# Where GpSimd's two subtractions for the memory activations stand in its instruction order

## The chip, the cores and the metric

The kernel runs on all 8 cores of one Trainium2 chip. Each core computes 128 of the 1024 output rows; there is no exchange between cores. The metric is the device time of the slowest core in microseconds (us).

## The reference

One layer of a streaming encoder. After an RMSNorm, one projection feeds three mixers (sparse attention over the top 256 keys, sliding-window attention, a Mamba-2 scan) and three sigmoid gates. The merged result goes through an output projection, then cross-attention to 256 memory rows, then a SwiGLU feed-forward:

```
g = sigmoid(gates).reshape(b, s, 3, d)
merged = g[:, :, 0] * y_dsa + g[:, :, 1] * y_swa + g[:, :, 2] * y_ssm
x = x + merged @ w_out
x = x + memory_cross_attention(rms(x, norm_xa), rms(mem, norm_mem), xa_wq, xa_wkv, q_norm, k_norm, xa_wo)
x = x + swiglu_ffn(rms(x, norm_ffn), w_gate_up, w_down)
```

The change concerns the activations of the memory rows, `rms(mem, norm_mem)`, which are multiplied by `xa_wkv` much later than they are prepared.

## The kernel before, in words

**Two-part products.** Every large product is made from three matmuls on rounded operands: high times high, high times low, low times high. The high part is a copy of the operand rounded by ScalarE, the low part is the remainder, operand minus high part. Weights arrive from device memory as a stream of 200 numbered chunks (128x1024 words each). For each chunk ScalarE rounds (`wH <- wraw`, line 1113), and VectorE (line 1512) or GpSimd (line 564) subtracts (`wL <- wraw, wH`). Until the chunks of swa1, every third chunk belongs to GpSimd. TensorE waits for the remainder (`lo_ready`) before it uses a chunk (`gemm`, line 577). Seven buffers (`wraw`) hold arriving chunks and five hold the split ones; the load of chunk c into `wraw` waits until chunk c-7 has its remainder.

**The stage around the change.** Sparse attention runs over 16 heads, one per iteration u (lines 944 to 976). In an iteration TensorE makes the scores of head u (lines 893, 894), one weight chunk of a gate or of swa0 with the weighted sum of head u-2 in between (lines 577, 914), and turns the probabilities of head u-1 (line 602). Chunk 62 is the first of gate4, 66 of gate5, 70 of swa0, 74 of swa1; iteration u uses chunk 62+u up to u = 11. Where a chunk is the first of its tile (u = 4 and 8), it comes after the turn, because gate4, gate5 and swa0 share bank 1 and ScalarE must have read the one ahead.

**ScalarE's order.** In iteration u it makes the exponentials of head u, copies half of the turned head u-1, and rounds chunk 66+u (chunk 66 is rounded ahead of u = 0). After the chunk of u = 2 and of u = 4 it rounds one half of the memory activations (`mH`, line 1377, which counts up `m_hi`): so half 0 stands behind chunk 68 and half 1 behind chunk 70.

**GpSimd's order.** A loop over all chunks (lines 558 to 564) handles those that are GpSimd's (here 63, 66, 69 and 72), and a dictionary `besides` places other pieces of work ahead of a chunk number: `own_x` at 70, `own_skip` at 78, and `memory_rest` at 66. `memory_rest` waits for `m_hi` of each half and subtracts (`mL`, line 539). GpSimd executes strictly in this order. The low parts `mL` are read by TensorE from line 994 on (`m_lo`), behind dsa1.

Of the kernel before, what the change touches and what calls it, by code (L numbers as in the profile page):

```python
# [15 lines left out]
F32 = mybir.dt.float32  # L16
F32R = mybir.dt.float32r
ALU = mybir.AluOpType
# [25 lines left out]
MT = N_MEM // P  # L44
# [32 lines left out]
def stream_plan():  # L77


    chunks, tiles = [], {}  # L80

    def tile(name, weight, c0, n, k0=0, k1=KT):
        kn = WORDS // n
        tiles[name] = (len(chunks), (k1 - k0) // kn, n, kn)
        for k in range(k0, k1, kn):
            chunks.append((weight, k, kn, c0, n))

    tiles["ctx"] = (0, KT // CTX_K, CTX, CTX_K)
    for k in range(0, KT, CTX_K):
        chunks.append(("ctx", k, CTX_K, 0, CTX))  # L90
    tile("iq", "w_in", C_IQ, 512)
    tile("skv", "w_in", C_SK, 256)
    for i in range(2):
        tile(f"dq{i}", "w_in", C_Q + 512 * i, 512)
    for j in XBC_ORDER:
        tile(f"xbc{j}", "w_in", C_XBC + P * j, P)
    for i in range(2):
        tile(f"z{i}", "w_in", C_Z + 512 * i, 512)
    for i in range(2):
        tile(f"sq{i}", "w_in", C_SQ + 512 * i, 512)  # L100

    def gates(*numbers):
        for i in numbers:
            tile(f"gate{i}", "w_in", C_G + 512 * i, 512)

    def pair(name, weight):
        for i in range(2):
            tile(f"{name}{i}", weight, 512 * i, 512)

    gates(2, 3, 0, 1, 4, 5)  # L110
    pair("swa", "w_br_swa")
    pair("dsa", "w_br_dsa")
    tile("mem0", "xa_wkv", 0, 512)
    pair("ssm", "w_br_ssm")
    tile("mem1", "xa_wkv", 512, 512)
    pair("out", "w_out")
    tile("mem2", "xa_wkv", 1024, 512)
    pair("xq", "xa_wq")
    tile("mem3", "xa_wkv", 1536, 512)
    pair("xo", "xa_wo")  # L120

    def gate_up(c):
        n = min(512, DFF - 512 * c)
        tile(f"g{c}", "ffn_w_gate_up", 512 * c, n)
        tile(f"u{c}", "ffn_w_gate_up", DFF + 512 * c, n)

    def down(c):
        tile(f"dn{c}", "ffn_w_down", 0, D, 4 * c, min(4 * c + 4, FT))

    gate_up(0)  # L130
    for c in range(1, FFC):
        gate_up(c)
        down(c - 1)
    down(FFC - 1)
    return chunks, tiles
# [12 lines left out]
N_RAW, N_SPLIT = 7, 5  # L148
# [17 lines left out]
def build(nc, ap, out):  # L166
    chunks, tiles = stream_plan()
    n_chunks = len(chunks)
    n_ctx = tiles["ctx"][1]

    on_pool = [n == P or (c % 3 == 0 and c < tiles["swa1"][0]) for c, (_, _, _, _, n) in enumerate(chunks)]
    lo_count = [sum(x == on_pool[c] for x in on_pool[:c + 1]) for c in range(n_chunks)]

    ctx = ExitStack()
    with ctx:
        def sem(name):
            return ctx.enter_context(nc.semaphore(name))

        def sb(name, shape, dt=F32, stack=ctx):
            return stack.enter_context(nc.sbuf_tensor(name, shape, dt))  # L180
# [6 lines left out]
        mL = sb("mL", [P, MT, KT, P], F32R)  # L187
# [56 lines left out]
        mH = sb("mH", [P, MT, KT, P], F32R, g2)  # L244
# [10 lines left out]
        mem_g = xkT[:, :, :].rearrange("p k t -> p (k t)").rearrange("p (m d) -> p m d", m=MT)  # L255
# [8 lines left out]
        def banks(b):  # L264
# [21 lines left out]
        m_in, m_ss, m_rs, m_tr, m_g, m_hi, m_lo = (  # L286
            sem(f"m_{x}") for x in ("in", "ss", "rs", "tr", "g", "hi", "lo"))
# [31 lines left out]
        def sm_(c, n=1):  # L319
            return small[:, c:c + n]  # L320
# [4 lines left out]
        def wide(x, shape):  # L325
            return x.unsqueeze(len(shape) - 1).to_broadcast(shape)

        def flat(x):
            return x.rearrange("p a b -> p (a b)")

        def by(x, n):

            return x.rearrange("p (a b) -> p a b", a=n)

        def used_by(name):
            c0, count, _, _ = tiles[name]
            return c0 + count - n_ctx
# [20 lines left out]
        def read_out(eng, *names):  # L358

            for name in names:  # L360
                bank, n = TURN[name]
                eng.wait_ge(free[bank], n + 1)
# [10 lines left out]
        c_sliding, c_sparse = tiles[IN_SLIDING[0]][0], tiles[IN_SPARSE[0]][0]  # L373
# [19 lines left out]
        def parts_of(c):  # L393

            _, k, kn, _, n = chunks[c]
            src = raw_of(c)[0]
            if c < n_ctx:
                return src, flat(cH[:, k:k + kn, :]), flat(cL0[:, k:k + kn, :] if k < KT - 2 else cL1[:, k - KT + 2:k - KT + 2 + kn, :])
            return src, wH[:, slot(c), :], wL[:, slot(c), :]
# [100 lines left out]
        @block.gpsimd  # L500
        def _(pool):
            pool.memset(ident[:, :], 0.0).then_inc(s_const, 1)
            pool.memset(ones[:, :], 1.0).then_inc(s_const, 1)
            pool.memset(cmask[:, :], 0.0).then_inc(s_const, 1)
            pool.wait_ge(s_const, 3)
            pool.affine_select(out=ident[:, :], in_=ident[:, :], compare_op=ALU.not_equal, fill=1.0, base=0,
                               pattern=[[-1, P]], channel_multiplier=1).then_inc(s_const, 1)

            pool.affine_select(out=tri[:, :], in_=ones[:, :], compare_op=ALU.is_ge, fill=0.0, base=0,
                               pattern=[[1, P]], channel_multiplier=-1).then_inc(s_const, 1)  # L510
            pool.affine_select(out=after[:, :], in_=ones[:, :], compare_op=ALU.is_ge, fill=0.0, base=-1,
                               pattern=[[-1, P]], channel_multiplier=1).then_inc(s_const, 1)
            pool.affine_select(out=cmask[:, :], in_=cmask[:, :], compare_op=ALU.is_ge, fill=NEG, base=0,
                               pattern=[[1, P]], channel_multiplier=-1).then_inc(s_const, 1)
            def own_norms():

                read_out(pool, "dq0", "dq1")

                pool.wait_ge(ck_t, 2)
                pool.wait_ge(ix_w, 1)  # L520
                pool.wait_ge(dt_s, 2)
                pool.wait_ge(ik, 3)
                pool.tensor_tensor(acc[:, 0, :], q_tok[:, :], q_tok[:, :], ALU.mult).then_inc(p_sq, 1)
                pool.wait_ge(kv_out, 1)
                kr = kvt[:, :, 0:HD]
                pool.tensor_tensor(by(acc[:, 1, 0:NB * HD], NB), kr, kr, ALU.mult).then_inc(p_sq, 1)

            def own_scaled():

                pool.wait_ge(p_rs, 2)  # L530
                pool.wait_ge(ix_acc, IDX_HEADS + 1)
                for half in range(2):
                    pool.tensor_tensor(by(tmp[:, 0, :], NB)[:, :, half * HD:(half + 1) * HD], kvt[:, :, 0:HD],
                                       wide(sm_(N_K, NB), [P, NB, HD]), ALU.mult).then_inc(p_sc, 1)

            def memory_rest():
                for m in range(MT):
                    pool.wait_ge(m_hi, m + 1)
                    pool.tensor_tensor(flat(mL[:, m, :, :]), mem_g[:, m, :], flat(mH[:, m, :, :]).bitcast(F32), ALU.subtract)\
                        .then_inc(m_lo, 1)  # L540

            def x_by_head(dst, row):
                return pool.tensor_tensor(by(dst, HEADS), by(xtok, HEADS), wide(row, [P, HEADS, HD]), ALU.mult)

            def own_x():

                pool.wait_ge(masked, 3)
                x_by_head(xdt[:, :], dts[:, 0, OWN, :]).then_inc(d_x, 1)

            def own_skip():  # L550

                pool.wait_ge(a_s, HEADS)
                x_by_head(skip, rowp[:, R_SKIP:R_SKIP + HEADS]).then_inc(d_skip, 1)


            besides = {tiles[f"xbc{XBC_ORDER[2]}"][0]: own_norms, tiles[f"xbc{XBC_ORDER[4]}"][0]: own_scaled,
                       tiles["swa0"][0]: own_x, tiles["dsa0"][0]: own_skip, tiles["gate5"][0]: memory_rest}
            for c in range(n_chunks):
                if c in besides:
                    besides[c]()  # L560
                if on_pool[c]:
                    src, hi, lo = parts_of(c)
                    pool.wait_ge(w_hi, c + 1)
                    pool.tensor_tensor(lo, src, hi.bitcast(F32), ALU.subtract).then_inc(w_lo_p, 1)  # L564
# [1534 lines left out]
```

## Time and profile before

| | us |
|---|---|
| median of 3 runs (662.05 to 731.95) | 662.36 |
| the profiled execution | 662.37 |
| its span, slowest core (core 5) | 660.6 |
| spans of the cores | 654.5 to 660.6 |
| TensorE busy | 603.0 (91%) |
| VectorE busy | 512.5 (78%) |
| ScalarE busy | 374.4 (57%) |
| GpSimd busy | 94.1 (14%) |

The profiled execution's own time is its span and 1.8 us around it. TensorE is busy in nine tenths of the span, and its matmuls are pipelined, so the idle pieces and their releasers say more than the share.

### The profile page before, as it was taken

To read this page: it belongs to the slowest core of one execution; us is meant where nothing else is said; L and a number is where in the kernel's file an instruction comes from. 1 tells how busy PE (TensorE), PEld (TensorE's weight loads), DVE (VectorE), ACT (ScalarE), POOL (GpSimd) and SP (SyncE) were. 2 spreads that over 40 slices of the span, in tenths; PEclk is the share of its full clock that TensorE was granted. 3 is DMA by queue.
4 is the path that set the end of the run, shared out by engine and by line. 5 is a ranking of instruction groups with operands and counts; after the bars stand their busy time and mean duration, and the time that the engine had idled before them with its cause. 6 is when DMAs were issued, how large, how long until landed. Compare 5 with 4: busy or idle time off the path is not lost.

```text
span 660.6 us, 8300 instructions; the slowest of 8 cores (654.5 to 660.6 us)
## 1 busy us (share of the span) xinstructions
PE 603.0 (91%) x3167; PEld 508.5 (77%) x3167; DVE 512.5 (78%) x603; ACT 374.4 (57%) x522; POOL 94.1 (14%) x52
## 2 busy tenths in 40 slices
PE   7989999999999996659878999989989989999996
PEld 7989988888888884449666888778867767788884
DVE  3686779999999778787842575798898848899983
ACT  5765664342222377538662654667575636988881
POOL 2011375112110124212024101000000000000000
PEclk8999999999999999889997999979999999999998
DMA  8853662101101187565304331367989857999960
GB/s 246 286 151 118 184 197 66 64 32 63 35 33 33 62 264 244 151 204 161 96 0 138 118 96 34 118 197 232 325 267 337 285 146 242 336 338 312 338 219 32
DMA packets 31704, 112.29 MB, mean 170 GB/s; under 512 B 3760, under 2 KB 4144, under 8 KB 31664
## 3 DMA queue, kind: packets, MB, share of 16 engines
q1 hardware_dynamic: 31664, 111.76, 53.5%
q8 instruction: 25, 0.41, 0.3%
q14 instruction: 15, 0.12, 0.1%
HBM read 111.22 MB, written 0.52 MB: 169 GB/s over the span
## 4 chain that ended last, share of the span: by engine, by line
PE 76%; DVE 14%; ACT 4%; issue 3%; DMA 2%; POOL 1%; SPq 0%; DVEq 0%; ACTq 0%
PE ps L577 24%; PE ps L602 6%; PE ps L756 6%; PE ps L758 6%; PE ps L757 6%; DVE wL L1512 5%; PE ps L914 4%; PE ps L830 2%; PE ps L832 2%; PE ps L831 2%; DMA kvt<-in_x_win 2%; PE ps L780 2%; PE ps L1084 2%; PE ps L1086 2%; PE ps L1085 2%
## 5 line engine op out<-in xcount | busy, mean ns | idle before, releaser
L1113 ACT ACTIVATE wH<-wraw 128x1024 fp32r<-128x1024 f32 x151 | 156.2, 1054 | 36.5 <-PE ps L577 24.4
L1512 DVE TENSOR_TENSOR wL<-wraw,wH 128x1024 fp32r<-128x1024 f32 x120 | 154.6, 1317 | 18.4 <-ACT wH L1113 15.5
L564 POOL TENSOR_TENSOR wL<-wraw,wH 128x1024 fp32r<-128x1024 f32 x31 | 75.8, 2448 | 227.8 <-ACT wH L1113 227.8
L577 PE MATMUL ps<-wH,a0H 128*128 128x512 f32 x128 | 55.1, 430 | 26.1 <-DVE wL L1512 15.7
L756 PE MATMUL ps<-uH,wH 128*128 128x512 f32 x160 | 64.2, 401 | 0.6 <-DVE sc L1627 0.6
L757 PE MATMUL ps<-uL,wH 128*128 128x512 f32 x160 | 63.2, 395 | 0.0
L758 PE MATMUL ps<-uH,wL 128*128 128x512 f32 x160 | 63.2, 395 | 0.0
L577 PE MATMUL ps<-wH,a1H 128*128 128x512 f32 (+1 forms) x144 | 56.5, 392 | 1.8 <-ACT xv L1442 0.8
L1512 DVE TENSOR_TENSOR wL<-wffn,wH 128x1024 fp32r<-128x1024 f32 x45 | 52.8, 1221 | 5.6 <-ACT wH L1113 4.5
L577 PE MATMUL ps<-wH,a1L 128*128 128x512 f32 (+1 forms) x144 | 55.4, 384 | 0.0
L577 PE MATMUL ps<-wL,a1H 128*128 128x512 f32 (+1 forms) x144 | 55.1, 383 | 0.0
L577 PE MATMUL ps<-wL,a0H 128*128 128x512 f32 x128 | 53.9, 421 | 0.0
L577 PE MATMUL ps<-wH,a0L 128*128 128x512 f32 x128 | 53.2, 416 | 0.0
L577 PEld LDWEIGHTS ps<-wH,a0H 128*128 128x128 f32 x128 | 25.4, 198 | 34.1 <-issue 18.3
L1113 ACT ACTIVATE wH<-wffn 128x1024 fp32r<-128x1024 f32 x45 | 46.5, 1058 | 8.2 <-PE ps L577 4.9
L1668 DVE SCALAR_TENSOR_TENSOR acc<-ps,pcol,acc 128x1023 f32<-128x1023 f32 (+5 forms) x36 | 41.3, 1146 | 6.3 <-ACT acc L1215 5.4
L914 PEld LDWEIGHTS ps<-kvt,pT 128*128 128x128 f32 x256 | 37.8, 193 | 9.6 <-ACT pT L1353 5.8
L1652 DVE MAX8 small<-sc 128x8 f32<-128x1024 f32 x32 | 39.2, 1225 | 0.7
L914 PE MATMUL ps<-kvt,pT 128*128 128x64 f32 x256 | 36.1, 266 | 3.6 <-ACT pT L1353 2.1
L1648 DVE MATCH_REPLACE8 sc<-small,sc 128x1024 f32<-128x1024 f32 x32 | 38.7, 1210 | 0.0
L1346 ACT ACTIVATE tmp<-tmp,small 128x1024 f32<-128x1024 f32 x16 | 19.9, 1241 | 32.5 <-DVE small L1827 32.5
L756 PEld LDWEIGHTS ps<-uH,wH 128*128 128x128 f32 x160 | 30.0, 188 | 8.0 <-DVE sc L1627 1.0
(299 smaller groups left out, 1268.5 us busy)
## 6 DMA issues: line engine op xcount, KB each, us to landing
wraw<-in_wstream SPq DMA_DIRECT2D x151, 512.0 KB, 6.0
wffn<-in_wstream SPq DMA_DIRECT2D x45, 512.0 KB, 12.7
xin<-in_x_win SPq DMA_DIRECT2D x4, 512.0 KB, 9.5
wraw<-in_wstream SPq DMA_DIRECT2D x4, 344.0 KB, 9.8
kvt<-in_x_win SPq DMA_DIRECT2D x2, 512.0 KB, 9.8
sc<-in_x_win SPq DMA_DIRECT2D x2, 512.0 KB, 8.9
xv<-in_mem SPq DMA_DIRECT2D x2, 512.0 KB, 8.7
sc<-in_bar SPq DMA_DIRECT2D x1, 512.0 KB, 4.2
```

What stands on the lines that cost most here:

```text
L564: pool.tensor_tensor(lo, src, hi.bitcast(F32), ALU.subtract).then_inc(w_lo_p, 1)
L577: done = mm(*args, **kwargs)
L602: last = turn(dst[:, k * P:(k + 1) * P], src[:, k * P:(k + 1) * P], ident[:, :])
L756: mm(dst, w, uH[:, b0:b1, k, :], start=(k == 0), stop=False)
L757: mm(dst, w, uL[:, b0:b1, k, :], start=False, stop=False)
L758: last = mm(dst, wl, uH[:, b0:b1, k, :], start=False, stop=(k == KT - 1))
L914: ins = mm(ps[:, bank_no(f"dv{half}"), o:o + HD], pT[:, u % 2, b * P:(b + 1) * P], kvt[:, b, HD:2 * HD], start=(b == 0), stop=(b == NB - 1))
L1113: act.activation(hi, src, ACT.Copy).then_inc(w_hi, 1)
L1512: dve.tensor_tensor(lo, src, hi.bitcast(F32), ALU.subtract).then_inc(w_lo_d, 1)
L1648: dve.match_replace(out=sc[:, :], in_to_replace=sm_(M8, 8), in_values=sc[:, :], imm_value=TAKEN).then_inc(tk_rep, 1)
L1652: dve.max(sm_(M8, 8), sc[:, :]).then_inc(tk_max, 1)
L1668: dve.scalar_tensor_tensor(out=acc[:, t % 2, a + back:S], in0=conv_out(t)[:, 0:S - a - back], scalar=col(CW + tap * XC + j), in1=acc[:, t ...
```

## The change

`memory_rest` now handles one half instead of both, and `besides` places the two calls separately. `c_sparse` is 62 and `N_SPLIT` is 5, so half 0 stands ahead of chunk 69 and half 1 ahead of chunk 71. Nothing else is changed: the same instructions are executed on every engine, with the same operands and the same waits.

```diff
-            def memory_rest():
-                for m in range(MT):
-                    pool.wait_ge(m_hi, m + 1)
-                    pool.tensor_tensor(flat(mL[:, m, :, :]), mem_g[:, m, :], flat(mH[:, m, :, :]).bitcast(F32), ALU.subtract)\
-                        .then_inc(m_lo, 1)
+            def memory_rest(m):
+                pool.wait_ge(m_hi, m + 1)
+                pool.tensor_tensor(flat(mL[:, m, :, :]), mem_g[:, m, :], flat(mH[:, m, :, :]).bitcast(F32), ALU.subtract)\
+                    .then_inc(m_lo, 1)
...
             besides = {tiles[f"xbc{XBC_ORDER[2]}"][0]: own_norms, tiles[f"xbc{XBC_ORDER[4]}"][0]: own_scaled,
-                       tiles["swa0"][0]: own_x, tiles["dsa0"][0]: own_skip, tiles["gate5"][0]: memory_rest}
+                       tiles["swa0"][0]: own_x, tiles["dsa0"][0]: own_skip, c_sparse + N_SPLIT + 2: lambda: memory_rest(0), c_sparse + N_SPLIT + 4: lambda: memory_rest(1)}
```

## Rows read from the trace of the kernel before

**Rows 1.** Spans of the cores: us, mean granted TensorE clock.
```profile
core 3: 654.5 us, clock 0.978
...
core 5: 660.6 us, clock 0.976
```

**Rows 2.** Waits of TensorE over the span: total us, times, longest us.
```profile
PE ps L577 <- DVE wL L1512: 15.7, 7, 4.4
PE ps L577 <- POOL wL L564: 9.3, 2, 8.1
```

**Rows 3.** Timeline of TensorE: start us, us, engine, line, operation [idle before].
```profile
333.09 0.48 PE L893 MATMUL ps<-kh,dqs 128*128 128x512 f32 x1
...
338.03 0.48 PE L893 MATMUL ps<-kh,dqs 128*128 128x512 f32 x1
...
340.95 1.04 PE L602 MATMUL ps<-ident,tmp 128*128 128x128 f32 x8
350.12 0.76 PE L577 MATMUL ps<-wH,a0H 128*128 128x512 f32 x1 [8.13 <-POOL wL L564]
...
364.08 0.48 PE L893 MATMUL ps<-kh,dqs 128*128 128x512 f32 x1
...
369.01 0.48 PE L893 MATMUL ps<-kh,dqs 128*128 128x512 f32 x1
...
374.21 0.40 PE L893 MATMUL ps<-kh,dqs 128*128 128x512 f32 x1
```

**Rows 4.** Timeline of GpSimd, the same columns.
```profile
335.94 2.38 POOL L539 TENSOR_TENSOR mL<-xkT,mH 128x1024 fp32r<-128x1024 f32 x1 [22.10 <-ACT mH L1377]
345.35 2.34 POOL L539 TENSOR_TENSOR mL<-xkT,mH 128x1024 fp32r<-128x1024 f32 x1 [7.04 <-ACT mH L1377]
347.64 4.67 POOL L564 TENSOR_TENSOR wL<-wraw,wH 128x1024 fp32r<-128x1024 f32 x2
352.27 1.90 POOL L543 TENSOR_TENSOR bar<-xin,dts 128x1024 f32<-128x1024 f32 x1
```

**Rows 5.** Timeline of ScalarE: chunk 66, chunk 69, gate4 read, the second half.
```profile
318.85 1.05 ACT L1113 ACTIVATE wH<-wraw 128x1024 fp32r<-128x1024 f32 x1
...
338.80 1.05 ACT L1113 ACTIVATE wH<-wraw 128x1024 fp32r<-128x1024 f32 x1
339.75 0.59 ACT L1259 ACTIVATE gates<-ps 128x512 f32<-128x512 f32 x1
...
344.23 1.04 ACT L1377 ACTIVATE mH<-xkT 128x1024 fp32r<-128x1024 f32 x1
```

**Rows 6.** Stretches: length, busy us of PE, PEld, DVE, ACT, POOL, then PEclk, DMA, GB/s.
```profile
342.00:350.00 8.00, 0.00 (x0) 0.00 (x0) 0.69 (x1) 3.27 (x5) 4.66 (x3) 0.73 0.00 0
350.00:356.00 6.00, 5.88 (x16) 4.75 (x16) 1.23 (x2) 0.00 (x0) 4.17 (x2) 0.50 0.72 178
```

**Rows 7.** Timeline of VectorE ahead of and behind its pause.
```profile
338.92 1.22 DVE L1512 TENSOR_TENSOR wL<-wraw,wH 128x1024 fp32r<-128x1024 f32 x1
...
354.77 1.23 DVE L1824 CUSTOM_DVE_ANT_0 tmp<-ps,sc 128x1024 f32<-128x1024 f32 x1 [12.04 <-PE ps L894]
```

**Rows 8.** Timeline near 233 us: one subtraction on each engine.
```profile
232.62 2.40 POOL L564 TENSOR_TENSOR wL<-wraw,wH 128x1024 fp32r<-128x1024 f32 x1 [3.92 <-ACT wH L1113]
...
233.52 2.57 DVE L1512 TENSOR_TENSOR wL<-wraw,wH 128x1024 fp32r<-128x1024 f32 x1 [1.01 <-ACT wH L1113]
```

**Rows 9.** Waits: SyncE's DMA queue over the span; ScalarE of core 7 from 224 us.
```profile
SPq L449 <- POOL wL L564: 165.2, 23, 23.6
...
ACT wH L1113 <- DMA wraw<-in_wstream: 1.4, 3, 0.7
```

**Rows 10.** Stretch behind the next pause, core 5 and core 3, columns as in Rows 6.
```profile
427.00:445.00 18.00, 15.07 (x70) 12.87 (x69) 17.29 (x20) 12.33 (x13) 0.00 (x0) 0.81 0.64 190
...
427.00:445.00 18.00, 17.99 (x88) 15.49 (x89) 17.16 (x19) 11.81 (x17) 0.00 (x0) 0.91 0.68 234
```

## The prediction

> **What bounds the kernel now.** I read four views in this order. The spans of the cores come first: the slowest is core 5 with 660.6 us, whose trace I use, and the fastest is 654.5 us [rows 1]. The profiled execution took 662.37 us, so 1.8 us lie around the span, and it stands 0.01 us above the median of 662.36; the sum below can be read against either.
>
> The waits of TensorE come second. It is busy 91% of the span, so any idle piece with a releaser is worth naming. The largest total is for VectorE's remainders, 15.7 us in 7 pieces; the largest single piece is one wait of 8.1 us for a remainder that GpSimd makes [rows 2]. I asked the same view around 340 us on the other seven cores: each has this piece, with the same 8.1 us. So it is a property of the order, not an accident of one core.
>
> The timeline of TensorE shows the place. Its turn of head 3 starts at 340.95 and takes 1.04, then nothing runs for 8.13 us, until 350.12 [rows 3]. That is iteration 4 of the sparse attention, where chunk 66, the first of gate5, is used behind the turn. In the timeline of GpSimd the cause is plain [rows 4]: it idles 22.10 us for the first half of `mH`, subtracts 2.38, idles another 7.04 for the second half, subtracts 2.34, and only then does chunks 66 and 69 in one piece of 4.67 from 347.64 on. The first of these ends near 349.97, and TensorE starts 0.15 later. Chunk 66 had been rounded by ScalarE at 318.85 + 1.05 = 319.90 [rows 5]. It lay ready for 28 us while GpSimd waited for a rounding that ScalarE does at 344.23, four iterations further on.
>
> The pause costs more than its length. In 342 to 350 us the granted clock has a mean of 0.73, and in 350 to 356 us, with TensorE busy again, it is 0.50, the 1.2 GHz level [rows 6]: it fell while the engine was idle and rose only after it had worked for some microseconds.
>
> **The change part by part.** It removes no instruction and adds none; it reorders five pieces on GpSimd, none of which issues a DMA.
>
> First, chunk 66 is no longer behind the two waits. GpSimd can start it when it is rounded, 319.90, and ends at about 319.90 + 2.4 = 322.3, the duration from the pair (4.67 / 2). TensorE wants it at 341.99, the end of the turn. What is late next? The bank of gate5 is freed when ScalarE has read gate4, 339.75 + 0.59 = 340.34 [rows 5], which is also ahead of 341.99. So the next limit is TensorE's own work, and the whole 8.13 us go.
>
> Second, the subtraction of half 0 stands ahead of chunk 69. Its input is ready when it is now (335.94), it ends at 338.32, and chunk 69, rounded at 338.80 + 1.05 = 339.85, ends near 342.3. TensorE uses it in iteration 7. Third, `own_x` (1.90) then runs from about 342.3 to 344.2 and half 1 from 345.3, when ScalarE has rounded it, to 347.7. Behind it stands chunk 72, rounded in iteration 6, some 20 us ahead of its use in iteration 10. The four pieces after chunk 66 cost nothing: each ends at least 5 us ahead of its reader, and the low parts of the memory are first read behind dsa1, over 80 us later. If that cover were gone, each would cost at most its 1.9 to 2.4 us.
>
> Now the length of the iterations. The undisturbed iteration is the distance of two first score matmuls: 338.03 - 333.09 = 4.94, and 369.01 - 364.08 = 4.93. One in which the chunk comes behind the turn, as in iteration 4, is iteration 8: 374.21 - 369.01 = 5.20 [rows 3]. Iterations 4 to 7 should therefore take 5.20 + 3 x 4.93 = 19.99 us. They take 369.01 - 338.03 = 30.98. The difference is **10.99 us**: 8.13 of wait, and 2.86 for the matmuls at the lower clock. The second term agrees with the clock rows: 5.88 us of busy time at 0.50 are worth about 2.9 at full clock [rows 6].
>
> Do the other engines follow at that pace? VectorE's pause of 12.04 and its work after it were released by TensorE's scores [rows 7]; the loop has run at 4.94 with these same engines before and behind the pause; ScalarE's second rounding of `mH` (344.23 to 345.27) ends before the exponential of head 5 can start, as the scores of head 5 would begin at 338.03 + 5.20 = 343.23 and the reduction needs over 2 us more. So I take the full 10.99. On the other cores the wait is the same and only the clock's term differs a little, so the slowest of eight moves by about as much.
>
> Fourth, SyncE's queue. The load of chunk 73 waits for the remainder of 66: its queue waited 23.6 us in one piece for GpSimd [rows 9]. It will start near 322, and those of 74 to 76 will be spread over the next 20 us where they now come as one burst at 350. In the pause and just before it the DMA share is 0.00 [rows 6], so they collide with nothing, and I cost this at zero. Lower bound of this term: zero, since no engine waits for a DMA here now; upper bound: the largest such wait of any core, 1.4 us in 3 pieces on core 7 [rows 9].
>
> Sum: 662.37 - 10.99 = **651.4 us**, ratio 0.983. A change within 2% (13.2 us) is about what a measurement of this kernel cannot tell from none.
>
> One price has no row in this place: GpSimd's subtraction beside VectorE's, where both engines read two SBUF operands. In the pause they never met. Near 233 us they did: VectorE's subtraction took 2.57 us instead of 1.22, and it ended 1.07 after GpSimd's [rows 8]. So one waits for the other. Lower bound zero, upper bound GpSimd's 2.38 for each meeting. In the new order I find one: GpSimd is ready for chunk 69 at 339.85 and VectorE's piece of 1.22 from 338.92 ends at 340.14 [rows 7]. GpSimd loses 0.3 us with 10 us to spare; I take zero on the path. The Trainium skill (SBUF — State Buffer, Who interferes with whom) says that a VectorE instruction with two SBUF inputs contends with a GpSimd instruction that reads SBUF, and that the second to issue blocks fully. By that rule the trace agrees, and it speaks against moving GpSimd's work out of a pause into a busy stretch; the rival below prices it.
>
> **The rivals.**
>
> *The gain is given back later (8%).* Everything behind iteration 8 starts 11 us earlier. If the feed-forward stage were held by its weight loads, part would be lost there. For it: the DMA share is 0.89 to 0.94 from 450 to 600 us. Against it: ScalarE, first to touch a chunk, waits for a DMA at most 1.4 us on any core behind 224 us [rows 9], and all loads are released by work that moves along. If half is lost: 662.4 - 5.5 = 656.9.
>
> *The clock behind the next pause falls otherwise (27%: 12% more gain, 15% less).* Near 431 us all cores pause again; core 5 then has clock 0.81 over 18 us, core 3 0.91 [rows 10]. In time at half clock these are 0.19 x 18 x 2 = 6.8 and 3.2 us, costing 3.4 and 1.6. Cores differ because their clocks fall and rise at other moments. If the slowest cores were to draw the short stretch, 1.8 us more are gained: 649.6; with a second such stretch, 647.8, beyond 2%. If one long stretch is added: 651.4 + 3.4 = 654.8. Against both: seven of eight cores already have 0.81 there, and the slowest of eight moves little.
>
> *The engines block each other (3%, the slower side).* GpSimd's five pieces, 2.3 + 2.38 + 2.3 + 1.90 + 2.34 = 11.3 us, now run beside VectorE's busy stretches. If each stopped a VectorE instruction on which TensorE waits for its full length, and the clock fell again for 2.9: 651.4 + 11.3 + 2.9 = 665.6, slower by 3.2. It decides from 11 us of blocking on. Against it: VectorE's loop work mostly reads PSUM, not two SBUF operands, and iterations beside GpSimd's first subtraction (335.94) lasted the plain 4.94.
>
> *The edit does not do what it says (2%).* If chunk 66 were still late, by a rank in the dictionary that is not reached in time, the time stays at 662.4. Against: the loop meets 66 with no entry left at that number, and ScalarE's order (68, half 0, 69, 70, half 1, 71) matches the new places.
>
> **How the numbers follow.** The forecast of 651.4 with its near variation gets 60%, the rivals 8, 27, 3 and 2%. The range of 648.4 to 655.0 holds the forecast, the bounds of the unknown terms (0 to 1.4 for the loads, 0 to 2.4 for one meeting) and the clock's cases except the farthest; outside lie the loss of half the gain, the slower side, no effect and a double luck with the clock, together under 20%. Faster by over 2% needs less than 649.1 us: half of the 12% in which the clock gives more, and 4% for scatter of the forecast itself, 10%. Slower by over 2% (above 675.6) needs more than any case gives: 1%. The rest, 89%, lies within 2%.
>
> **What would show each step.** The piece of 8.1 us for GpSimd is gone from TensorE's waits on all cores; GpSimd's chunk 66 stands near 320 us and `mL` twice, near 336 and 345; the first score matmuls of iterations 4 to 8 lie 5.2, 4.9, 4.9 and 4.9 apart; the clock stays 1.00 from 342 to 356; SyncE's wait of 23.6 is gone; everything behind is earlier by 11 us. A new TensorE wait for chunk 69, VectorE subtractions of over 2 us in 320 to 350, or ScalarE waits for DMA behind 450 would make it wrong.

## The result, and the profile after

| | before | after |
|---|---|---|
| runs that the ratio uses, us | 662.05, 662.36 | 653.50, 655.21, 656.32, 656.42 |
| profiled execution, us | 662.37 | 653.50 |
| spans of the cores, us | 654.5 to 660.6 | 646.8 to 651.8 |
| ratio | | 0.9897, 95% interval 0.9854 to 0.9940 |

The changed kernel is faster by 1.0%, some 7 us. The median of its timed runs, 655.77 us, lies above the forecast of 651.4 and outside the range that ended at 655.0. In some executions, of the kernel before as of the others, whole dies run at a lower clock and the time is longer (667 to 732 us above); the ratios leave these out, and where too few others remain no ratio is given.

The waits of TensorE (core 7, the slowest, 300 to 420 us; columns: total us, times, longest) show what went and what came:

```profile
PE ps L913 <- ACT pT L1352: 2.1, 2, 1.6
PE ps L601 <- DVE y_tok L1790: 1.6, 1, 1.6
PE ps L857 <- ACT pT L1315: 1.4, 2, 0.7
```

The piece of 8.1 us for GpSimd [rows 2] is gone, on every core (in the whole span no core waits more than 1.2 us for one of its `wL`). Another wait stands there that the kernel before did not have: 1.6 us for VectorE's `y_tok`. The timeline of GpSimd on the same core (start us, us, operation, idle before) has the new order:

```profile
317.24 2.40 POOL L563 TENSOR_TENSOR wL<-wraw,wH 128x1024 fp32r<-128x1024 f32 x1 [6.14 <-ACT wH L1112]
336.62 2.38 POOL L538 TENSOR_TENSOR mL<-xkT,mH 128x1024 fp32r<-128x1024 f32 x1 [16.98 <-ACT mH L1376]
340.61 2.43 POOL L563 TENSOR_TENSOR wL<-wraw,wH 128x1024 fp32r<-128x1024 f32 x1 [1.61 <-ACT wH L1112]
343.00 1.90 POOL L542 TENSOR_TENSOR bar<-xin,dts 128x1024 f32<-128x1024 f32 x1
346.03 2.37 POOL L538 TENSOR_TENSOR mL<-xkT,mH 128x1024 fp32r<-128x1024 f32 x1 [1.13 <-ACT mH L1376]
```

Chunk 66 now stands 19 us ahead of half 0, where it stood behind both halves [rows 4]. The timeline of TensorE, first score matmul of heads 4, 5, 6, 7 and 8:

```profile
338.71 0.48 PE L892 MATMUL ps<-kh,dqs 128*128 128x512 f32 x1
...
343.90 0.39 PE L892 MATMUL ps<-kh,dqs 128*128 128x512 f32 x1
...
348.76 0.48 PE L892 MATMUL ps<-kh,dqs 128*128 128x512 f32 x1
...
353.70 0.48 PE L892 MATMUL ps<-kh,dqs 128*128 128x512 f32 x1
...
358.63 0.48 PE L892 MATMUL ps<-kh,dqs 128*128 128x512 f32 x1
```

The distances are 5.19, 4.86, 4.94 and 4.93, in all 19.92, where the sum of the prediction had 19.99. Before it was 30.98 [rows 3]. So the term of 10.99 us came out as forecast, to 0.1 us. After the change the stretch takes 19.9 us on all eight cores; before it took 30.9 to 31.1 on seven and 29.6 on core 3. What ate into the gain lies four iterations ahead of it. Two lines of VectorE's timeline around the start of the sparse attention:

```profile
317.30 2.38 DVE L1784 TENSOR_TENSOR small<-small 128x16 f32<-128x16 f32 x1 [1.07 <-ACT small L1326]
319.71 0.25 DVE L1786 RECIPROCAL small<-small 128x16 f32<-128x16 f32 x1
```

An addition of 16 columns takes 2.38 us. It began 0.06 us after GpSimd's subtraction of chunk 66 (317.24) and ended 0.04 after it. In the kernel before, the same instruction (core 5) is this row:

```profile
320.04 0.17 DVE L1785 TENSOR_TENSOR small<-small 128x16 f32<-128x16 f32 x1 [1.07 <-ACT small L1327]
```

It adds the exponentials of the sinks to the sums of the sliding softmax. ScalarE makes these exponentials right behind its rounding of chunk 66 (core 7, changed kernel):

```profile
316.11 1.05 ACT L1112 ACTIVATE wH<-wraw 128x1024 fp32r<-128x1024 f32 x1
317.06 0.21 ACT L1326 ACTIVATE small<-small 128x16 f32<-128x16 f32 x1
```

The first of these releases GpSimd, the second VectorE. Behind the addition stand the reciprocal, the scaling of the sliding output `y_tok`, and TensorE's turn of it, which closes iteration 0:

```profile
321.34 1.09 PE L601 MATMUL ps<-ident,y_tok 128*128 128x128 f32 x8 [1.62 <-DVE y_tok L1790]
```

The 2.2 us of blocking are partly covered by TensorE's own work; 1.62 us of idle time remain. Cores 1, 3, 4 and 7 have this wait. On the other four the clock had already fallen around head 0 (0.50 to 0.55 in 318 to 321 us), so that TensorE's own matmuls took longer and covered the late turn. On core 7 the clock fell behind the wait. The stretches of core 7 (length, then busy us of PE, PEld, DVE, ACT, POOL, then PEclk, DMA, GB/s):

```profile
322.00:329.00 7.00, 5.38 (x31) 4.30 (x30) 6.36 (x13) 4.79 (x8) 0.00 (x0) 1.00 0.41 142
329.00:333.00 4.00, 4.00 (x20) 3.61 (x19) 0.00 (x0) 1.51 (x3) 0.00 (x0) 0.57 0.06 17
...
342.00:350.00 8.00, 8.00 (x52) 7.04 (x50) 3.30 (x7) 6.01 (x9) 5.27 (x3) 1.00 0.38 125
```

In 342 to 350 us the clock is at full level, as forecast (0.73 before, [rows 6]). But a stretch near the 1.2 GHz level now stands at 329 to 333 us, behind two idle pieces of 1.62 us in TensorE's timeline (the new one, and one for the probabilities that was there before).

The distance from head 0's first scores to head 4's collects both effects. The table gives it for every core, from the start times of these matmuls:

| | heads 0 to 4, us, sorted | mean | heads 4 to 8, mean |
|---|---|---|---|
| before | 18.1 (seven cores), 19.5 | 18.3 | 30.9 |
| after | 19.8, 19.8, 19.8, 19.9, 20.5, 21.5, 21.5, 23.1 | 20.7 | 19.9 |

In the mean of the cores heads 4 to 8 gained 10.9 us, and heads 0 to 4 gave back 2.5.

### The profile page after: what moved, and what is told of

Same layout as the page of the kernel before. It is cut to its first block, busy times and chain, and to the rows that moved or that the text cites. A ratio compares the mean times of both kernels' runs of the same rounds, so it can differ in the third digit from the quotient of the medians.

```text
span 651.8 us, 8300 instructions; the slowest of 8 cores (646.8 to 651.8 us)
## 1 busy us (share of the span) xinstructions
PE 605.9 (93%) x3167; PEld 511.1 (78%) x3167; DVE 513.7 (79%) x603; ACT 374.8 (58%) x522; POOL 96.0 (15%) x52
## 4 chain that ended last, share of the span: by engine, by line
PE 78%; DVE 14%; ACT 3%; issue 3%; DMA 1%; POOL 0%; SPq 0%; DVEq 0%; ACTq 0%
PE ps L576 24%; PE ps L601 6%; PE ps L755 6%; PE ps L756 6%; PE ps L757 6%; DVE wL L1511 5%; PE ps L913 4%; PE ps L829 2%; PE ps L831 2%; PE ps L830 2%; PE ps L779 2%; PE ps L1083 2%; PE ps L1085 2%; PE ps L1084 2%; PE ps L621 2%
## 5 line engine op out<-in xcount | busy, mean ns | idle before, releaser
L576 PE MATMUL ps<-wH,a0H 128*128 128x512 f32 x128 | 56.6, 442 | 14.1 <-DVE wL L1511 11.8
L576 PE MATMUL ps<-wL,a0H 128*128 128x512 f32 x128 | 55.3, 432 | 0.0
L576 PE MATMUL ps<-wH,a0L 128*128 128x512 f32 x128 | 54.9, 429 | 0.0
L1651 DVE MAX8 small<-sc 128x8 f32<-128x1024 f32 x32 | 39.2, 1224 | 0.7
L757 PEld LDWEIGHTS ps<-uH,wL 128*128 128x128 f32 x160 | 30.0, 187 | 7.3
```

The costliest lines, as they stand in the source:

```text
L576: done = mm(*args, **kwargs)
L757: last = mm(dst, wl, uH[:, b0:b1, k, :], start=False, stop=(k == KT - 1))
L1651: dve.max(sm_(M8, 8), sc[:, :]).then_inc(tk_max, 1)
```

## The experiments

A "meeting" is here a VectorE instruction that starts while GpSimd executes one. Two theories stood at the start. **A**: the small addition is blocked by GpSimd's chunk 66, holds TensorE back by 1.6 us and lets the clock fall. **B**: the missing part is where the clock happens to fall, whatever GpSimd does. The first four kernels ran on one chip, on which the kernel before has a median of 677.90 us. From 560 to 620 us the mean clock was 0.81 to 0.86 in all four kernels (cores 0 and 4). The changed kernel, core 4:

```profile
560.00:620.00 60.00, 59.39 (x233) 49.17 (x232) 51.16 (x46) 44.47 (x46) 0.00 (x0) 0.81 1.00 333
```

So their ratios are compared with those of the first chip, not their times.

**The addition kept clear of chunk 66 by a wait.**

```
+                if c == c_sparse + 4:
+                    pool.wait_ge(b_fin, 3)
```

> The changed kernel, but GpSimd also waits for VectorE's 128x16 addition of the sliding softmax sums (b_fin at 3) ahead of chunk 66. Theory A (this small addition, 0.17 us with two operands in SBUF, is blocked by GpSimd's subtraction of chunk 66 and holds TensorE back): the addition is back at 0.17 us on all cores, TensorE's wait of 1.6 us for it is gone, the distance from the first scores of head 0 to those of head 4 is 18.1 us again (19.8 to 23.1 in the changed kernel), heads 4 to 8 stay at 19.9, and the time is 1.7 to 3.4 us under the changed kernel's, 650.5 to 653. Theory B (the missing part of the gain is where the clock happens to fall, whatever GpSimd does): the distance stays at 19.8 or more on most cores and the time at about 655.

Measured: ratio 0.9836 (0.9805 to 0.9867), median 666.95 us. The addition takes 0.17 or 0.18 us on all cores, and heads 4 to 8 take 19.9. The ratio rests on two runs, and its interval overlaps that of the changed kernel on this chip (0.9858 to 0.9918, below), so the time alone does not separate the two; the addition and the distances do. Heads 0 to 4 take 18.1 on four cores, and 19.6, 19.7, 20.4 and 20.5 on the others, which have no new wait either and whose clock had fallen around head 0: theory A's 18.1 on all cores was too simple. VectorE and GpSimd on core 2:

```profile
317.99 0.17 DVE L1786 TENSOR_TENSOR small<-small 128x16 f32<-128x16 f32 x1 [1.07 <-ACT small L1328]
...
318.49 1.29 DVE L1792 TENSOR_TENSOR y_tok<-ps,small 128x512 f32<-128x512 f32 x2
```
```profile
318.25 2.41 POOL L565 TENSOR_TENSOR wL<-wraw,wH 128x1024 fp32r<-128x1024 f32 x1 [6.46 <-DVE small L1786]
```

The two scalings of `y_tok` run in the middle of GpSimd's piece and are not blocked: their inputs are one PSUM and one SBUF operand.

**ScalarE's exponential of the sinks ahead of its rounding of chunk 66.**

```
-            act.wait_ge(b_fin, 1)
-            act.activation(sm_(BSNK, HEADS), ...)
...
+                if u == PAIRS:
+                    act.wait_ge(b_fin, 1)
+                    act.activation(sm_(BSNK, HEADS), ...)
                 round_chunks(c_sliding + u + N_SPLIT)
```

> The changed kernel, but ScalarE makes the exponential of the sinks before it rounds chunk 66, not after. Theory A: the small addition comes about 1 us earlier and GpSimd's subtraction starts behind it, so there is no meeting; head 0 to head 4 takes 18.1 us or up to 1 us less, since the addition itself is on the chain; the time is 650 to 653. Theory B: no difference from the changed kernel, 655.

Measured: ratio 0.9823 (0.9780 to 0.9866), median 667.27 us. Heads 0 to 4: 18.1 on four cores, 19.6 to 20.5 on the rest, mean 19.0. The addition ends 0.8 us ahead of GpSimd's start. Theory A again. VectorE and GpSimd on core 0:

```profile
319.78 0.17 DVE L1785 TENSOR_TENSOR small<-small 128x16 f32<-128x16 f32 x1
```
```profile
320.77 2.41 POOL L563 TENSOR_TENSOR wL<-wraw,wH 128x1024 fp32r<-128x1024 f32 x1 [6.25 <-ACT wH L1112]
```

**Chunk 66 by VectorE, the order of the kernel before otherwise.**

```
-... or (c % 3 == 0 and c < tiles["swa1"][0]) ...
+... or (c % 3 == 0 and c < tiles["swa1"][0] and c != tiles["gate5"][0]) ...
```

> The kernel before, with one thing changed: chunk 66 is subtracted by VectorE, and both halves of the memory stay where they stood in GpSimd's order. Theory A: TensorE's wait of 8.1 us is gone, and so is the meeting, since GpSimd does nothing near the small addition; head 0 to 4 takes 18.1 us (VectorE idles 4 us in iteration 1, which covers 1.2 us more), heads 4 to 8 take 19.9, the time is 650.5 to 653. Chunk 69 is then ready near 350, ahead of its use at 353. Theory B: as the changed kernel, 655. If the pause was not due to chunk 66's place in GpSimd's order, it stays and the time is 662.

Measured: ratio 0.9862 (0.9844 to 0.9880), median 668.24 us. The pause is gone although both halves stand where they stood, so the pause was chunk 66's place behind them. Heads 0 to 4 take 18.1 on five cores and 18.8 in the mean; heads 4 to 8 take 20.2, 0.3 more than in the others, for a reason that no run isolates. Here the two engines meet later, behind the second half. VectorE and GpSimd on core 1:

```profile
348.63 2.18 DVE L1512 TENSOR_TENSOR wL<-wraw,wH 128x1024 fp32r<-128x1024 f32 x1
```
```profile
347.35 2.38 POOL L564 TENSOR_TENSOR wL<-wraw,wH 128x1024 fp32r<-128x1024 f32 x1
349.69 2.88 POOL L543 TENSOR_TENSOR bar<-xin,dts 128x1024 f32<-128x1024 f32 x1
```

VectorE's subtraction took 2.18 us instead of 1.22, beginning inside GpSimd's chunk 69, and GpSimd's `own_x`, which began inside that subtraction, 2.88 instead of 1.90. So the price falls on either engine, whichever comes second.

**The changed kernel beside them.**

> The changed kernel as it is, beside the others on the same chip. Theory A: head 0 to head 4 takes 19.8 to 23.1 us on every core, the small addition 2.3 us, the time 655 (653.5 to 656.5). Theory B: head 0 to head 4 varies from core to core between 18.1 and 23.

Measured: ratio 0.9888 (0.9858 to 0.9918), median 669.71 us; the first chip had 0.9897. The addition takes 2.34 to 2.38 us on all eight cores, heads 0 to 4 take 19.8, 19.9, 21.5 and five times 23.1. The blocking of the addition does not vary, while the clock's part does. Theory A explains the floor: no core is under 19.8, where each of the three kernels above has four or five cores at 18.1. The spread above the floor is the clock's, as theory B has it, but not "whatever GpSimd does": how often it comes with the meeting and without is counted further down, under the step that failed.

For the other kernels no ratio could be given. Their verdicts rest on the stretch from head 0 to head 8 alone.

**Chunk 66 in four pieces.**

```
+                    if c == c_sparse + 4:
+                        for q in range(3):
+                            a = slice(q * 256, (q + 1) * 256)
+                            pool.tensor_tensor(lo[:, a], src[:, a], hi[:, a].bitcast(F32), ALU.subtract)
+                        a = slice(768, 1024)
+                        pool.tensor_tensor(lo[:, a], src[:, a], hi[:, a].bitcast(F32), ALU.subtract).then_inc(w_lo_p, 1)
+                        continue
```

> The changed kernel, but GpSimd subtracts chunk 66 as four pieces of 128x256, one behind the other, in place of one of 128x1024. Theory A1 (VectorE's small addition is blocked until the one GpSimd instruction in progress ends): the addition takes at most one piece, 0.4 to 0.8 us instead of 2.35, which the 0.6 us that its chain has to spare covers; TensorE's wait of 1.6 us is gone and the time is near that of the kernel with the added wait, ratio 0.983 to the kernel before. Theory A2 (blocked until GpSimd has no work left): the addition still takes 2 us or more and the ratio stays at 0.989.

Measured: the addition takes 0.70 to 0.71 us on all cores, which decides for A1: the block lasts until the GpSimd instruction in progress ends, not until GpSimd has no more work. Core 3, VectorE and then GpSimd:

```profile
317.89 0.71 DVE L1791 TENSOR_TENSOR small<-small 128x16 f32<-128x16 f32 x1 [1.07 <-ACT small L1333]
```
```profile
317.83 2.13 POOL L566 TENSOR_TENSOR wL<-wraw,wH 128x256 fp32r<-128x256 f32 x3 [6.15 <-ACT wH L1119]
319.92 0.74 POOL L568 TENSOR_TENSOR wL<-wraw,wH 128x256 fp32r<-128x256 f32 x1
```

GpSimd pays for it: the four pieces take 2.83 us together instead of 2.40. TensorE's wait for `y_tok` is gone. Heads 0 to 4 take 18.2 or 18.3 on four cores and 19.5 to 21.5 on the rest. The expected ratio stays untested.

**One tensor operand instead of two.**

```
-            dve.tensor_tensor(sm_(BSUM, HEADS), sm_(BSUM, HEADS), sm_(BSNK, HEADS), ALU.add)
+            dve.tensor_scalar(sm_(BSUM, HEADS), sm_(BSUM, HEADS), 1.0, None, ALU.add)
```

> The changed kernel, but the small addition has one tensor operand: the sums plus the constant 1.0 instead of plus the sinks' exponentials (so the sinks are left out of the result). Same place, same size, same overlap with GpSimd's chunk 66. If what blocks is the second SBUF operand, it takes 0.2 us and TensorE's wait of 1.6 us is gone. If any VectorE instruction between SBUF and SBUF is blocked, or one in the fast mode of the 128x1024 TENSOR_SCALAR that takes 0.69 us, it still takes 2.3 us.

Measured: 2.33 to 2.38 us on all cores, so the second operand is not what matters alone. (The result of this kernel is not that of the reference, as the sinks are missing from the sums; the same holds for the next one.) Core 7:

```profile
319.16 2.38 DVE L1784 TENSOR_SCALAR small<-small 128x16 f32<-128x16 f32 x1 [1.07 <-ACT small L1326]
```

**A reciprocal in its place.**

```
-            dve.tensor_tensor(sm_(BSUM, HEADS), sm_(BSUM, HEADS), sm_(BSNK, HEADS), ALU.add)
+            dve.reciprocal(sm_(BREC, HEADS), sm_(BSUM, HEADS))
```

> The changed kernel, but a RECIPROCAL of the 128x16 sums stands where the small addition stood (the sinks are left out of the sums): one tensor operand, and a form with no fast mode. If GpSimd blocks only two-operand forms and fast-mode copies and scalars, it takes 0.25 us in the middle of GpSimd's chunk 66, TensorE's wait of 1.6 us is gone, and heads 0 to 4 take 18.1 us where the clock stays up. If GpSimd blocks every VectorE instruction with its input and output in SBUF, it takes 2.3 us.

Measured: 0.25 to 0.26 us on all cores, at the start of GpSimd's piece. Core 2:

```profile
320.03 0.26 DVE L1784 RECIPROCAL small<-small 128x16 f32<-128x16 f32 x1 [1.07 <-ACT small L1326]
```
```profile
319.97 2.40 POOL L563 TENSOR_TENSOR wL<-wraw,wH 128x1024 fp32r<-128x1024 f32 x1 [6.14 <-ACT wH L1112]
```

TensorE's wait for `y_tok` is gone with it, and heads 0 to 4 take 18.1 on four cores, 19.7 to 20.5 on the rest. Together: a two-operand form with both in SBUF is blocked, a TENSOR_SCALAR from SBUF to SBUF is blocked, a RECIPROCAL is not, and a two-operand form with one input in PSUM is not. The Trainium skill (SBUF — State Buffer, Who interferes with whom) says that VectorE instructions with two SBUF inputs, and copies and scalars in the two-port fast modes, contend with GpSimd, and that the later one blocks fully. These traces agree for the first kind: 2.38 instead of 0.17 us. For the second they fit it, 2.38 us, but no run shows in which mode this TENSOR_SCALAR ran; that it was a fast one is inferred.

**Both halves ahead of chunk 71.**

```
-... c_sparse + N_SPLIT + 2: lambda: memory_rest(0), c_sparse + N_SPLIT + 4: lambda: memory_rest(1)
+... c_sparse + N_SPLIT + 4: lambda: (memory_rest(0), memory_rest(1))
```

> The changed kernel, but both halves of the memory stand ahead of chunk 71, so that of the moved pieces only chunk 66 and 69 and own_x are early. Theory A (the cost is in chunk 66's new place alone): the small addition 2.35 us, head 0 to 4 in 19.8 to 23.1 us, heads 4 to 8 in 19.9, ratio 0.989 as the changed kernel. Theory C (the halves' own places cost something): under 0.989.

Measured: the addition 2.35 to 2.38 us, heads 0 to 4 from 19.9 to 23.1 (mean 21.9), heads 4 to 8 in 19.9. So this other place of the halves, also behind chunk 66, changes nothing from head 0 to head 8. The ratio, and with it theory C for the rest of the kernel, stays untested.

**The kernel before with the exponential first.** The edit is that of the second experiment.

> The kernel before, with ScalarE's exponential of the sinks ahead of its rounding of chunk 66, and nothing else. It tells how much of the second experiment's gain is its own: the addition comes 1 us earlier, but TensorE did not wait for it before (it turned the sliding output at once behind its own matmuls), so theory A expects no change: TensorE's wait of 8.1 us stays and the ratio is 1.000, within 0.997 to 1.003. If the chain through the addition is the limit before iteration 1, 0.998.

Measured: the pause stays, heads 4 to 8 take 29.6 to 32.3 us. On cores 3, 6 and 7 heads 0 to 4 take 18.1, as before, though the addition is 1 us earlier; the other five take 19.6 to 20.8. So the second experiment's gain over the changed kernel is the missed meeting, not the earlier addition. The fastest run took 662.32 us, that of the kernel before on this chip 662.61; no ratio could be given.

**The exponential first and the changed kernel again, in more rounds.** The edits are those told above.

> The kernel with ScalarE's exponential of the sinks first, again, in more rounds and beside the changed kernel on the same chip. Theory A: ratio 0.982 to 0.985 to the kernel before, 0.3 to 0.7% under the changed kernel. If the difference between the two was scatter, both show the same ratio.

> The changed kernel, beside it: ratio 0.987 to 0.991 by theory A; the small addition takes 2.3 us on all cores.

Measured: there is no ratio. The two fastest runs with the exponential first took 651.92 (the profiled one, spans 643.1 to 650.2) and 652.38 us, the fastest of the kernel before on that chip 662.99. That is 0.983 or 0.984 from single runs, in line with the ratio above, and no more than that; the changed kernel has no run to set beside them, so the expected difference between the two in time stays untested here. In the traces: heads 0 to 4 take 18.1 on five cores and 20.4 to 21.3 on three (mean 19.1) against 19.8 to 23.1 (mean 21.8) in the changed kernel.

## Why the prediction was wrong

**The removed wait: right.** The 8.13 us are gone on all cores, nothing took their place at chunk 66, and the 2.86 us for the slow matmuls behind them went too. The term of 10.99 us was measured as 10.9 in the mean of the cores. The kernel with the added wait, which has this term without the meeting, has the ratio 0.9836, from two runs on a chip where the kernel before takes 677.90 us; the forecast was 0.983.

**Chunk 69, `own_x` and the halves at no cost: right.** On core 7 they ended about 0.7 us behind the times that the text gave for core 5, each well ahead of its reader, and moving the halves again changed nothing in this stretch.

**SyncE's queue at zero: nothing speaks against it.** Its longest wait for GpSimd is 14.8 us in place of 23.6 [rows 9], and ScalarE's waits for a DMA behind 224 us stay within 2.0 us per core.

**The step that failed** is the last of the change's parts, the price of GpSimd beside VectorE. The mechanism was right, and the text had named it together with the rule of the Trainium skill (SBUF — State Buffer, Who interferes with whom), but it counted the meetings wrongly: "In the new order I find one". It looked for them around chunk 69 and missed the first, at chunk 66 itself. The row was there to be seen: VectorE's addition at 320.04 us lies 0.14 us behind the rounding of chunk 66 at 319.90 [rows 5], inside the 2.4 us for which the text had just placed GpSimd's piece. It is no accident of one run: ScalarE rounds chunk 66 and then makes the exponential that releases the addition, and in all three profiled executions of the changed kernel the addition starts 0.06 us after GpSimd, on every core. An estimate from the trace of the kernel before: blocked until 322.3, the addition would end 2.1 us later than its 320.21. The scaling of `y_tok` had ended 0.5 us ahead of TensorE's turn, as two rows of core 5 show, so 1.6 would have stood in the sum, and 653.0 as the forecast.

```profile
320.54 1.29 DVE L1791 TENSOR_TENSOR y_tok<-ps,small 128x512 f32<-128x512 f32 x2
...
322.32 1.04 PE L602 MATMUL ps<-ident,y_tok 128*128 128x128 f32 x8
```

That alone still lies inside the range; what carried the time beyond 655.0 is this step together with the two that follow.

**What came on top by the clock.** Where the clock is at full level at head 0, the added 1.6 us of idle time are mostly followed by a low stretch in iterations 1 to 3, which costs another 1.6 or 3.2: heads 0 to 4 take 19.9, 21.5 or 23.1, against 18.1. Of the 15 cores with the wait in the three profiled executions of the changed kernel, one kept 19.9. Such a stretch can come without the wait, but rarely: one core with the exponential first took 21.3, one with chunk 66 in four pieces 21.5, while every other such core of the kernels without the wait took 18.1 to 18.3. Where the clock had fallen already, heads 0 to 4 take 19.8 to 20.5 with the meeting and 19.5 to 20.6 without (cores at a steady 0.81 left aside). That earlier fall is not the meeting's: two to four cores have it in each of these executions, with the meeting and without, and only one in the profiled execution of the kernel before, so that its mean of 18.3 is in part luck. Over the three profiled executions of the changed kernel the mean is 21.6 us, over the three of the kernels with the wait or with the exponential first 19.0. The difference of 2.5 agrees with those of the medians on one chip, 669.71 against 666.95 and 667.27. The rival on the clock had looked at the later pause only.

**The rivals.** The one on blocking was the true one in kind, and too coarse: it summed all five pieces to 11.3 us (its terms add up to 11.2) and got 3%, where a single piece was worth pricing by itself. What it took against itself, that VectorE's loop work mostly reads PSUM, holds for the loop; the addition stands ahead of it. The gain was not lost in the feed-forward stage by its loads. The one on the clock behind the next pause came true in part: from head 15 to the first product of the memory, seven cores took 42.1 to 42.3 us before and core 3 40.8; now core 1 takes 39.2, cores 0, 3, 4 and 7 take 40.8 or 40.9, and cores 2, 5 and 6 still 42.4.

**The slowest of eight did not move as much as the cores.** The text took it that "the slowest of eight moves by about as much". The mean of the eight spans fell from 658.8 us to 650.5 over the four runs of the changed kernel in the ratio, by 8.2, where 10.9 less 2.5 gives 8.4. But the slowest core stood 1.8 us above that mean in the profiled run of the kernel before (1.8 to 2.6 in the three later runs of it under 664 us) and stands 2.6 to 3.5 above it now. That takes the gain to some 7 us.

**What stays open** is why the spread grew. In the profiled execution the slowest two cores, 7 and 4, have the shorter next pause, but spent 93.2 and 93.3 us between the starts of the first and the last product of the memory (91.7 on all cores before) and 120.7 and 120.6 from the last product of the cross-attention's values to the end (119.2 to 119.9 before). Core 7 has low clock there, where core 5 of the kernel before had none:

```profile
482.00:487.00 5.00, 5.00 (x21) 4.09 (x20) 4.87 (x5) 1.75 (x5) 0.00 (x0) 0.66 0.97 324
533.00:541.00 8.00, 6.93 (x21) 5.39 (x20) 3.74 (x4) 3.83 (x5) 0.00 (x0) 0.57 0.79 273
```

Cores 1 and 3 of the same execution took 117.8 at the end, less than before. Whether the earlier start of these stages makes such stretches likelier was not settled; the interval of the ratio covers both 7 and 8.4 us.

## What to carry to other kernels

When work is moved from a pause into a busy stretch, write down the time it will occupy, and read the other engine's timeline for exactly that time, the smallest instructions included: an addition of 0.17 us cost 1.6, and on most cores more by the clock, because of whom it met. Two engines released by neighbouring instructions of a third met on every core here; changing the order of those two took the meeting away, and in the kernel before the same edit cost nothing in the stretch. A long instruction on the shared side can also be cut: a 128x16 addition took 0.7 us instead of 2.38 behind pieces of a quarter. And where the slowest of several cores sets the time, a forecast from one core's trace needs a term for the spread between them.

## What the runs showed of the hardware

A 128x16 TENSOR_SCALAR with one SBUF operand and a constant took 2.38 us beside a GpSimd subtraction, as long as a two-operand TENSOR_TENSOR, while a RECIPROCAL of the same shape in the same place took 0.25. The block ended with the GpSimd instruction in progress, even where another followed at once: 0.70 to 0.71 us beside pieces of a quarter. It also falls on GpSimd, whose 1.90 us of `own_x` became 2.88 behind a VectorE subtraction. And 1.6 us of added idle time in TensorE were followed by another 1.6 or 3.2 us lost by the clock, on most cores and not on others of the same execution.
